# A decoder layer on one core: the up projections in Strassen's form with seven products

## The chip, the cores and the metric

The kernel runs on one core of a Trainium2 chip. The metric is the device time of one execution in microseconds (us).

## The reference

One decoder layer on x (512 rows, width 1024), all float32. Four sub-layers, each with a norm ahead and a norm behind:

```python
h = h + 0.5 * rmsnorm(swiglu(rmsnorm(h, g_pre), w_gu, w_down), g_post)     # first feed-forward layer
h = h + rmsnorm(hybrid_mixer(rmsnorm(h, g_pre), ...), g_post)
h = h + rmsnorm(memory_cross_attention(...), g_post)
h = h + 0.5 * rmsnorm(swiglu(rmsnorm(h, g_pre), w_gu, w_down), g_post)     # second

def swiglu(x, w_gu, w_down):          # w_gu 1024 x 5632, w_down 2816 x 1024
    gate, up = jnp.split(x @ w_gu, 2, axis=-1)
    return (jax.nn.silu(gate) * up) @ w_down
```

The change concerns `x @ w_gu` of both feed-forward layers, the norm ahead of them, and how the product of gate and up reaches the down projection.

## The kernel before

Float32 products are made from three matmuls: every operand is split into a rounded part (hi, type fp32r) and the rest (lo), and `three` (lines 1402, 1403, 1406) issues hi x hi, lo x hi and hi x lo into one accumulation in PSUM.

Weights come through a ring of 4 slots, `raw`, of 1024 columns each (512 KB, two DMAs on SP's queue, line 477). For each block ACT copies `raw` into `w_hi` (L622), POOL subtracts `w_hi` from `raw` into `w_lo`, which lies over `raw` (L566), and PE uses both; `w_used` frees the slot. POOL does nothing else of weight. All blocks of all sub-layers go through this one ring in one order.

An up stage works on groups of four column tiles (two of gate, two of up, 128 columns each) for all 512 tokens: four blocks of two 128-row chunks of the weights each, 4 banks of PSUM, two groups of banks in turn. The activations are in `xh` and `xl`, chunk by chunk, transposed from the raw h; the norm's factor for a row is applied behind the projection, as `rinv` (L1087, L1088). Then Silu on ACT (L728), the product (L1094), `mid_hi` (L731) and `mid_lo` (L1100), for each group as it comes. Eleven groups; the first is issued singly, the rest in a loop of two.

The down stage takes 22 blocks of 128 rows of `w_down`; for each PE issues 8 output tiles (4 token tiles x 2 halves of 512 columns) x 3 matmuls. In the last two blocks it finishes tile after tile; ACT squares each tile (L674), DVE weighs it with the gain (L1044) and adds it to h (L1055, `finished`), while PE transposes h for the next sub-layer (L1451, `turn_half`) between its last tiles.

At the start PE transposes raw x (L1946) as its four tiles land; ACT and DVE make `xh` and `xl` (L634, L995), and DVE splits the first three weight blocks. POOL makes constants first (ident, ones, and, L574 to L589, `w_small`, `causal32`, a mask, `reset`, `sel32`). The small loads for the mixer follow the first four weight blocks in SP's queue.

Before the second up stage, the memory sub-layer's output projection goes through the ring (8 blocks), with the same ending by tiles; `opening_pair` then starts with the first 256 tokens as soon as they are transposed.

Engines run their instructions in order; between engines there are only semaphores.

Of the kernel before, what the change touches and what calls it, by code (L numbers as in the profile page):

```python
# [35 lines left out]
P = 128  # L36
# [34 lines left out]
B_UP1 = 0  # L71
B_DOWN1 = B_UP1 + FG * KB
# [13 lines left out]
B_UP2 = B_MO + DC  # L86
B_DOWN2 = B_UP2 + FG * KB
B_END = B_DOWN2 + FC
OUT_FIRST = (B_DOWN1, B_OUT, B_MO, B_DOWN2)
OUT_END = (B_IN, B_KV, B_UP2, B_END)  # L90


GAINS = ("ffn1_g_pre", "mix_g_pre", "mem_g_pre", "mem_g_kv", "ffn2_g_pre")
POSTS = ("ffn1_g_post", "mix_g_post", "mem_g_post", "ffn2_g_post")
G_PRE = (0, 8, 16, 32)
G_KV = 24
G_BA = 40
G_GLA = 42
G_ROWS = 46
GAIN_AT = (TC - 1) * P  # L100
# [10 lines left out]
STAT_BANK = (6, 2, 4, 6)  # L111
# [17 lines left out]
RINV = (1, 2, 2, 3)  # L129
# [36 lines left out]
N_CONSTS = 15  # L166
# [4 lines left out]
def build(nc, a, out):  # L171
    ctx = ExitStack()
    with ctx:
# [22 lines left out]
        xl = sb("xl", [P, DC, SEQ], F32R)  # L196
        row_at = top[0]
        g_row = sb("g_row", [P, D])
        raw_at = top[0]
        raw = sb("raw", [P, SLOTS, BW])  # L200
        w_lo = sb("w_lo", [P, SLOTS, BW], F32R, at=raw_at)
        w_hi = sb("w_hi", [P, SLOTS, BW], F32R)
        tmp = sb("tmp", [P, 4, SEQ])
        sq_at = top[0]
# [34 lines left out]
        mid_hi = sb("mid_hi", [P, FC, SEQ], F32R, at=shared)  # L239
        mid_lo = sb("mid_lo", [P, FC, SEQ], F32R, at=shared + 44 * kib)  # L240

        gain_rows = sb("gain_rows", [G_ROWS, P], at=shared + 16 * kib)

# [26 lines left out]
        causal32 = sb("causal32", [P, 3, P], at=shared + 98 * kib)  # L270
        reset = sb("reset", [P, SEQ], at=shared + 100 * kib)
# [20 lines left out]
        bank = [ctx.enter_context(nc.psum_tensor(f"bank{i}", [P, SEQ], F32)) for i in range(8)]  # L292
# [18 lines left out]

        xh_ready = sem("xh_ready")
# [7 lines left out]
        gate_scaled = sem("gate_scaled")  # L320
        up_scaled = sem("up_scaled")
# [79 lines left out]

        def at_turn(i, step, n):

            return n if i is None else i * step + n
# [8 lines left out]
        def x_count(s, c, half=1):  # L413

            return 2 * DC * s - DC + DC * half + c + 1 if s else c + 1
# [50 lines left out]
        def _(sp):  # L466
            def fetch(n, srcs, i=None, step=0):

                if n >= SLOTS:
                    sp.wait_ge(w_used, at_turn(i, step, n - SLOTS + 1))  # L470
                for piece, src in enumerate(srcs):
                    dst = raw[:, n % SLOTS, :]
# [6 lines left out]
            def up_cols(w, k, col):  # L479

                return [w[2 * k * P:(2 * k + 2) * P, bass.ds(col + u * FF, 2 * P)].rearrange(
                    "(k p) n -> p k n", p=P) for u in range(2)]
# [9 lines left out]
            def small_loads():  # L492
                post_row(0)
                sp.dma_start(b_f[:, :], a["mix_b_f"].rearrange("l (h o) -> (l h) o", o=1)).then_inc(small_landed, 16)
                sp.dma_start(w_a2[32:48, :], a["mix_w_a2"][0]).then_inc(small_landed, 16)
                sp.wait_ge(consts, 5)
# [11 lines left out]
            def swiglu_loads(w_gu, w_down, up, down, also=None):  # L508
                for k in range(KB):
                    fetch(up + k, up_cols(w_gu, k, 0))  # L510
                if also:
                    also()
                with sp.Fori(0, FG // 2) as i:
                    for k in range(2 * KB):
                        fetch(up + KB + k, up_cols(w_gu, k % KB, i * (4 * P) + (1 + k // KB) * 2 * P),
                              i, 2 * KB)
                for k in range(2):
                    fetch(down + k, row(w_down, k * P))
                with sp.Fori(0, (FC - 2) // 4) as i:
                    for k in range(4):  # L520
                        fetch(down + 2 + k, row(w_down, i * (4 * P) + (2 + k) * P), i, 4)
# [3 lines left out]
            swiglu_loads(a["ffn1_w_gu"][0], a["ffn1_w_down"][0], B_UP1, B_DOWN1, small_loads)  # L525
# [15 lines left out]
            for n in range(B_MO, B_UP2):  # L541
                fetch(n, row(a["mem_w_o"][0], (n - B_MO) * P))
            swiglu_loads(a["ffn2_w_gu"][0], a["ffn2_w_down"][0], B_UP2, B_DOWN2)
# [11 lines left out]
        def _(gp):  # L555
# [7 lines left out]
            def split(n, i=None):  # L563

                gp.wait_ge(hi_ready, at_turn(i, SLOTS, n + 1))
                gp.tensor_tensor(w_lo[:, n % SLOTS, :], raw[:, n % SLOTS, :],  # L566
                                 w_hi[:, n % SLOTS, :].bitcast(F32), ALU.subtract).then_inc(lo_ready, 1)
# [6 lines left out]
            const(gp.memset(w_small[:, :, :], 0.0))  # L574
# [7 lines left out]
            const(gp.memset(gla_mask[0:CHUNK, CHUNK:P], 0.0))  # L582

            const(gp.memset(reset[:, :], 1.0))
# [7 lines left out]
            gp.wait_ge(lo_ready, LEAD)  # L592
            split(3)
# [1398 lines left out]
```

## Time and profile before

| | us |
|---|---|
| median of 3 runs | 1197.01 |
| lowest, highest | 1194.49, 1197.28 |
| span of the profiled execution | 1195.5 |
| PE busy in it | 1164.9 |

The profile is of one execution; its time beyond the span is not given, the median of the runs is 1.5 us above the span. Engines: PE is TensorE, DVE VectorE, ACT ScalarE, POOL GpSimd, SP SyncE. A matmul's duration in the profile is longer than the distance to the next one, since they are pipelined: the cost of one is the distance between starts.

### The profile page before, as it was taken

Reading aid. Unit: us, or ns where it says so; the run is one execution under the profiler, and the core shown is the slowest. Engines: PE = TensorE matmul, PEld = TensorE weight load, DVE = VectorE, ACT = ScalarE, POOL = GpSimd, SP = SyncE. Lnnn points to the kernel's source line nnn. Section 1 sums busy time; section 2 is a strip of 40 time slices with the busy share of each in tenths; the row PEclk is TensorE's granted clock in tenths of the full one; section 3 lists DMA queues with packets and bytes.
Section 4 is the critical chain, followed back from the end, with each engine's and each line's share of the span. In section 5 each row is a group of like instructions: output and inputs, shape, how many; then the busy total and the mean of one; then the engine's idle time right before and its main releaser. Section 6 shows DMA issues by size and latency. Waiting matters only on the chain.

```text
span 1195.5 us, 14983 instructions
## 1 busy us (share of the span) xinstructions
PE 1164.9 (97%) x5565; PEld 965.6 (81%) x5565; DVE 349.9 (29%) x713; ACT 446.0 (37%) x728; POOL 473.2 (40%) x216
## 2 busy tenths in 40 slices
PE   8999999999999999999899999799999999999998
PEld 6888888888888778787778988578888888888886
DVE  3131221310006274655545114516113122130003
ACT  5232232332125455454535544425423223231213
POOL 2334344354443532222224754123434435435441
PEclk9999999999999999999999999899999999999999
DMA  5233333322222222111223442022323232323232
GB/s 198 88 98 96 96 97 95 98 97 98 93 101 72 81 95 72 53 53 46 79 71 114 159 136 86 18 71 71 106 88 105 88 105 88 105 88 106 88 105 107
DMA packets 83835, 110.91 MB, mean 93 GB/s; under 512 B 8718, under 2 KB 53836, under 8 KB 83788
## 3 DMA queue, kind: packets, MB, share of 16 engines
q1 hardware_dynamic: 83696, 110.24, 28.5%
q8 instruction: 32, 0.52, 0.2%
q14 instruction: 15, 0.12, 0.0%
q10 hardware_dynamic: 92, 0.02, 0.0%
HBM read 108.14 MB, written 2.10 MB: 92 GB/s over the span
## 4 chain that ended last, share of the span: by engine, by line
PE 68%; issue 19%; POOL 8%; DVE 3%; ACT 1%; DMA 0%; POOLq 0%; DVEq 0%; ACTq 0%
PE bank L1402 22%; PE bank L1403 22%; PE bank L1406 22%; POOL w_lo L566 8%; DVE h L1055 1%; PE bank L1946 0%; DVE bank L1044 0%; ACT w_hi L622 0%; DMA h<-in_x 0%; POOL q_lo L604 0%; POOL q_hi L604 0%; DVE tmp L1044 0%; DVE pt_lo L1175 0%; DVE xl L1004 0%; DVE f_ms L1042 0%
## 5 line engine op out<-in xcount | busy, mean ns | idle before, releaser
L566 POOL TENSOR_TENSOR w_lo<-raw,w_hi 128x1024 fp32r<-128x1024 f32 x193 | 462.0, 2404 | 700.5 <-ACT w_hi L622 687.4
L1402 PE MATMUL bank<-xh,w_hi 128*128 128x512 f32 (+1 forms) x920 | 353.4, 384 | 2.5 <-DVE xl L1004 1.2
L1403 PE MATMUL bank<-xh,w_lo 128*128 128x512 f32 (+1 forms) x920 | 351.9, 383 | 0.0
L1406 PE MATMUL bank<-xl,w_hi 128*128 128x512 f32 (+1 forms) x920 | 351.9, 383 | 0.0
L622 ACT ACTIVATE w_hi<-raw 128x1024 fp32r<-128x1024 f32 x196 | 204.9, 1057 | 361.3 <-DMA raw<-in_ffn_w_down 167.9
L1402 PEld LDWEIGHTS bank<-xh,w_hi 128*128 128x128 f32 x920 | 173.1, 188 | 37.4 <-issue 2.7
L1406 PEld LDWEIGHTS bank<-xl,w_hi 128*128 128x128 f32 x920 | 173.2, 188 | 34.0
L1403 PEld LDWEIGHTS bank<-xh,w_lo 128*128 128x128 f32 x920 | 173.2, 188 | 32.1
L1402 PE MATMUL bank<-w_hi,mid_hi 128*128 128x512 f32 x352 | 137.3, 390 | 0.0
L1406 PE MATMUL bank<-w_lo,mid_hi 128*128 128x512 f32 x352 | 137.0, 389 | 0.0
L1403 PE MATMUL bank<-w_hi,mid_lo 128*128 128x512 f32 x352 | 137.0, 389 | 0.0
L1087 DVE TENSOR_TENSOR tmp<-bank,rinv 128x512 f32<-128x512 f32 x44 | 30.2, 686 | 348.3 <-PE bank L1406 328.3
L728 ACT ACTIVATE tmp<-tmp 128x512 f32<-128x512 f32 x44 | 27.9, 633 | 151.9 <-DVE tmp L1087 151.9
L1402 PEld LDWEIGHTS bank<-w_hi,mid_hi 128*128 128x128 f32 x352 | 66.1, 188 | 14.3 <-DVE tmp L1088 0.6
L1406 PEld LDWEIGHTS bank<-w_lo,mid_hi 128*128 128x128 f32 x352 | 66.1, 188 | 13.9
L1403 PEld LDWEIGHTS bank<-w_hi,mid_lo 128*128 128x128 f32 x352 | 66.1, 188 | 13.4
L1402 PE MATMUL bank<-w_hi,xh 128*128 128x512 f32 x160 | 62.7, 392 | 0.2 <-DVE tmp L1248 0.2
L1406 PE MATMUL bank<-w_lo,xh 128*128 128x512 f32 x160 | 62.4, 390 | 0.0
L1403 PE MATMUL bank<-w_hi,xl 128*128 128x512 f32 x160 | 62.4, 390 | 0.0
L1044 DVE SCALAR_TENSOR_TENSOR bank<-bank,g_row 128x512 f32<-128x512 f32 x20 | 13.8, 692 | 152.0 <-ACT sq L674 152.0
L1175 DVE TENSOR_TENSOR pt_lo<-bank,pt_hi 128x256 fp32r<-128x256 f32 (+3 forms) x48 | 22.5, 468 | 60.4 <-ACT pt_hi L855 60.2
L1044 DVE SCALAR_TENSOR_TENSOR tmp<-bank,g_row 128x512 f32<-128x512 f32 x12 | 8.1, 683 | 105.8 <-ACT sq L674 105.8
(229 smaller groups left out, 1198.0 us busy)
## 6 DMA issues: line engine op xcount, KB each, us to landing
raw<-in_ffn_w_gu SPq DMA_DIRECT2D x176, 256.0 KB, 2.9
raw<-in_ffn_w_down SPq DMA_DIRECT2D x88, 256.0 KB, 2.8
raw<-in_mix_w_in SPq DMA_DIRECT2D x48, 256.0 KB, 2.8
raw<-in_mem_w_kv SPq DMA_DIRECT2D x32, 256.0 KB, 3.1
raw<-in_mix_w_out SPq DMA_DIRECT2D x16, 256.0 KB, 2.9
raw<-in_mem_w_q SPq DMA_DIRECT2D x16, 256.0 KB, 2.8
raw<-in_mem_w_o SPq DMA_DIRECT2D x16, 256.0 KB, 3.0
h<-in_x SPq DMA_DIRECT2D x4, 512.0 KB, 5.4
```

Of the source, the lines that this page charges most:

```text
L566: gp.tensor_tensor(w_lo[:, n % SLOTS, :], raw[:, n % SLOTS, :], w_hi[:, n % SLOTS, :].bitcast(F32), ALU.subtract).then_inc(lo_ready, 1)
L622: act.activation(w_hi[:, n % SLOTS, :], raw[:, n % SLOTS, :], ACT.Copy).then_inc(hi_ready, 1)
L728: act.activation(tmp[:, pair, :], tmp[:, pair, :], ACT.Silu).then_inc(silu_done, 1)
L1044: dve.scalar_tensor_tensor(out=weighted_at(n)[:, :], in0=out_bank(s, n)[:, :], scalar=POST_SCALE[s], in1=g_row[:, cols], op0=ALU.mult, op1 ...
L1055: dve.scalar_tensor_tensor(out=h[:, t, cols], in0=weighted_at(n)[:, :], scalar=f_rinv[:, r], in1=h[:, t, cols], op0=ALU.mult, op1=ALU.add) ...
L1087: dve.tensor_tensor(tmp[:, pair, :], b[pair][:, :], rinv[:, :], ALU.mult).then_inc(gate_scaled, 1)
L1175: dve.tensor_tensor(pt_lo[:, js, i * P:(i + 1) * P], p_bank(phase, k - late)[:, 0:nk * P].rearrange("p (j n) -> p j n", n=P), pt_hi[:, js, ...
L1402: pe.matmul(dst, w[0], x[0], start=start, stop=False, skip_group_check=loose)
L1403: pe.matmul(dst, w[1], x[0], start=False, stop=False, skip_group_check=loose)
L1406: return pe.matmul(dst, w[0], x[1], start=False, stop=stop, skip_group_check=loose)
```

## The change

For a pair of one gate and one up column tile, the weights are four operands of 512 rows x 128 columns, with the tokens in halves of 256. Strassen's form (Winograd's variant) makes the 2 x 2 block product from seven products instead of eight, with four sums of weight operands, four mixes of activations and seven additions of results.

- **Slots.** A slot (`u_raw`, `u_los`, `u_his`) holds half a unit: 8 planes of 256 columns, four loaded (512 KB, two DMAs with rows of 128 columns = 512 bytes) and four made by DVE (`up_sums`). Seven are split: ACT copies three, then four; POOL subtracts three, then four (`up_split`), in place over the raw planes, after all four sums. There are four slots in a ring of their own; two lie where the down weights' ring lies.
- **Norm ahead.** Rows are squared, normalised with the gain (`norm_rows`: one instruction of 1024 columns), mixed (`mix_rows`, 4 instructions of 512 columns for each pair of token tiles: DVE for both pairs in the first layer, POOL for one and DVE for the other in the second), transposed by PE (`turn_operands`), and split. `rinv` is gone there.
- **PE.** `part_products`: each half unit gives 7 products x 2 chunks x 3 matmuls of 256 columns. 22 units, 44 half units a layer; the first four are issued in pieces, as operands come; the others in a loop of four half units.
- **Evacuation.** ACT copies one product; DVE makes four additions from PSUM, ACT Silu, DVE the product into `mid` (unsplit). `mid_hi` and `mid_lo` are made during the down stage.
- **Order.** In the second layer three slots are fetched ahead, two of them during the memory sub-layer's output projection. POOL's constants for the mixer are made after the first layer's up stage, and the small loads are issued there.

```diff
+PRODUCTS = ((A11, "x", B11, 0), (A12, "x", B21, 1), (S4, "x", B22, 2), (A22, "t", T4, 3),
+            (S1, "t", T1, 4), (S2, "t", T2, 5), (S3, "t", T3, 6))
...
+        u_at = (pair_at[0], shared + 44 * kib, shared + 59 * kib, pair_at[1])
+        u_raw = [sb(f"u_raw{i}", [P, 8, Q], at=u_at[i]) for i in range(4)]
+        u_los = [sb(f"u_lo{i}", [P, 7, Q], F32R, at=u_at[i] + 4 * Q) for i in range(4)]
+        u_his = [sb(f"u_hi{i}", [P, 7, Q], F32R, at=u_at[i] + 32 * Q) for i in range(4)]
...
+            def up_split(s, m, i=None):
+                slot, n = u_slot(s, m), ahead(s, m)
+                gp.wait_ge(u_sum, at_turn(i, 4 * SLOTS, 4 * n + 4))
+                for part, ops in enumerate((slice(0, PLAIN), slice(PLAIN, 7))):
+                    gp.wait_ge(u_hi, at_turn(i, 2 * SLOTS, 2 * n + part + 1))
+                    gp.tensor_tensor(u_los[slot][:, ops, :], u_raw[slot][:, ops.start + 1:ops.stop + 1, :],
+                                     u_his[slot][:, ops, :].bitcast(F32), ALU.subtract).then_inc(u_lo, 1)
...
+            up_splits(0)
+            gp.wait_ge(u_used, UB)
             const(gp.memset(w_small[:, :, :], 0.0))
             const(gp.memset(causal32[:, :, :], 0.0))
...
+            def up_round(s, m, i=None):
+                slot, n = u_slot(s, m), ahead(s, m)
+                act.wait_ge(u_landed[slot], at_turn(i, LAND, LAND * (n // SLOTS + 1)))
+                act.activation(u_his[slot][:, 0:PLAIN, :], u_raw[slot][:, 1:PLAIN + 1, :], ACT.Copy).then_inc(u_hi, 1)
+                act.wait_ge(u_sum, at_turn(i, 4 * SLOTS, 4 * n + 4))
+                act.activation(u_his[slot][:, PLAIN:7, :], u_raw[slot][:, PLAIN + 1:8, :], ACT.Copy).then_inc(u_hi, 1)
...
+            def up_sums(s, m, i=None):
+                slot, n = u_slot(s, m), ahead(s, m)
+                dve.wait_ge(u_landed[slot], at_turn(i, LAND, LAND * (n // SLOTS + 1)))
+                a21, a22, a11, a12, s1, s2, s3, s4 = (u_raw[slot][:, k, :] for k in range(8))
+                dve.tensor_tensor(s1, a21, a22, ALU.add).then_inc(u_sum, 1)
+                dve.tensor_tensor(s3, a11, a21, ALU.subtract).then_inc(u_sum, 1)
+                dve.wait_ge(u_sum, at_turn(i, 4 * SLOTS, 4 * n + 1))
+                dve.tensor_tensor(s2, s1, a11, ALU.subtract).then_inc(u_sum, 1)
+                dve.wait_ge(u_sum, at_turn(i, 4 * SLOTS, 4 * n + 3))
+                dve.tensor_tensor(s4, a12, s2, ALU.subtract).then_inc(u_sum, 1)
...
+            def norm_rows(s, t):
+                dve.reciprocal(rinv_tok[:, t:t + 1], root_tok[:, t:t + 1]).then_inc(n_inv, 1)
+                dve.scalar_tensor_tensor(out=xn[:, t, :, :, :].rearrange("p a b n -> p (a b n)"), in0=h[:, t, :],
+                                         scalar=rinv_tok[:, t:t + 1], in1=g_pre[:, :], op0=ALU.mult,
+                                         op1=ALU.mult).then_inc(normed_x, 1)
...
+                with dve.Fori(0, (UB - SLOTS) // SLOTS) as i:
                     for g in range(2):
-                        group(1 + g, i)
+                        up_sums(s, SLOTS + 2 * g, i)
+                        unit(g, i)
+                        up_sums(s, SLOTS + 2 * g + 1, i)
+                        product(g, i)
...
+            def part_products(s, m, which, i=None):
+                for p in which:
+                    op, where, x_op, at = PRODUCTS[p]
+                    pe.wait_ge(u_lo, at_turn(i, 2 * SLOTS, 2 * n + (1 if op < PLAIN else 2)))
+                    x = x_operand(where, x_op)
+                    dst = unit_psum(u)[:, at, :]
+                    for j in range(2):
+                        kp, cols = 2 * half + j, slice(j * P, (j + 1) * P)
+                        last = three(dst, (hi[:, op, cols], lo[:, op, cols]), (x[0][:, kp, :], x[1][:, kp, :]),
+                                     half == j == 0 and at % 2 == 0, half == j == 1, True)
...
+                for m in range(2):
+                    part_products(s, m, (0, 1))
+                turn_operands(s, 2, range(1))
+                turn_operands(s, 3, range(1))
+                part_products(s, 2, (0, 1))
...
+                part_products(s, 2, range(2, len(PRODUCTS))).then_inc(u_used, 1)
+                part_products(s, 3, range(len(PRODUCTS))).then_inc(u_used, 1)
+                with pe.Fori(0, (UB - SLOTS) // SLOTS) as i:
+                    for k in range(SLOTS):
+                        m = SLOTS + k
+                        if k % 2 == 0:
+                            pe.wait_ge(ev_up, at_turn(i, 2, first + k // 2 + 1))
+                        part_products(s, m, range(len(PRODUCTS)), i).then_inc(u_used, 1)
```

## Rows read from the trace of the kernel before

**Rows 1.** The page: busy time, granted clock in 40 slices.

```profile
PE 1164.9 (97%) x5565; PEld 965.6 (81%) x5565; DVE 349.9 (29%) x713; ACT 446.0 (37%) x728; POOL 473.2 (40%) x216
...
PEclk9999999999999999999999999899999999999999
```

**Rows 2.** Windows: stretch, its length, busy us by engine, clock, DMA share, GB/s.

```profile
38.29:255.76 217.47, 217.47 (x960) 180.08 (x960) 49.81 (x80) 65.76 (x81) 95.14 (x40) 1.00 0.31 97
255.76:377.56 121.80, 121.80 (x545) 100.57 (x543) 15.22 (x29) 34.49 (x52) 52.57 (x22) 1.00 0.27 91
826.65:1069.75 243.10, 243.00 (x1128) 203.46 (x1129) 58.25 (x101) 80.26 (x109) 104.75 (x44) 1.00 0.31 97
```

**Rows 3.** Timeline of PE: start us, us, what.

```profile
640.27 0.39 PE L1402 MATMUL bank<-w_hi,xh 128*128 128x512 f32 x1
...
644.35 0.39 PE L1402 MATMUL bank<-w_hi,xh 128*128 128x512 f32 x1
...
650.12 0.28 PE L1402 MATMUL bank<-mem_hi,w_hi 128*128 128x256 f32 x1
...
655.15 0.28 PE L1402 MATMUL bank<-mem_hi,w_hi 128*128 128x256 f32 x1
```

**Rows 4.** By tile and by line: count, duration ns min/median/max, starts.

```profile
L566 POOL TENSOR_TENSOR w_lo<-raw,w_hi x193: 2354/2397/2961, 18.6 to 1173.5; 128x1024 fp32r<-128x1024 f32 x193
...
L1004 DVE SCALAR_TENSOR_TENSOR xl<-bank,gains,xh x48: 474/477/486, 377.1 to 836.5; 128x256 fp32r<-128x256 f32 x48
```

**Rows 5.** Timelines of POOL and DVE, 420 to 448 us.

```profile
419.91 2.52 POOL L566 TENSOR_TENSOR w_lo<-raw,w_hi 128x1024 fp32r<-128x1024 f32 x1 [4.75 <-ACT w_hi L622]
...
420.22 2.76 DVE L1256 TENSOR_TENSOR q_lo<-tmp,q_hi 64x512 fp32r<-64x512 f32 x1
...
422.39 2.84 POOL L566 TENSOR_TENSOR w_lo<-raw,w_hi 128x1024 fp32r<-128x1024 f32 x1
...
437.88 2.40 POOL L566 TENSOR_TENSOR w_lo<-raw,w_hi 128x1024 fp32r<-128x1024 f32 x1 [3.48 <-ACT w_hi L622]
...
437.94 2.88 DVE L1214 TENSOR_TENSOR ls_min<-ls_min,ls_abs 128x512 f32<-128x512 f32 x1
...
447.07 2.96 POOL L566 TENSOR_TENSOR w_lo<-raw,w_hi 128x1024 fp32r<-128x1024 f32 x1 [6.79 <-ACT w_hi L622]
...
447.08 0.69 DVE L1260 TENSOR_TENSOR k_lo<-tmp,k_hi_a 128x512 fp32r<-128x512 f32 x1
```

**Rows 6.** By line L1256 (ns min/median/max), and timelines of DVE and ACT.

```profile
L1256 DVE TENSOR_TENSOR q_lo<-tmp,q_hi x8: 670/687/2760, 415.2 to 420.2; 64x512 fp32r<-64x512 f32 x8
...
84.28 1.28 DVE L1094 TENSOR_TENSOR tmp<-tmp 128x512 f32<-128x512 f32 x2
...
86.23 1.99 ACT L622 ACTIVATE w_hi<-raw 128x1024 fp32r<-128x1024 f32 x2
```

**Rows 7.** Timeline and chain of the start; DMA issues of the up weights.

```profile
2.03 0.42 POOL L574 MEMSET w_small<- 128x384 f32 x1
...
4.64 5.38 PE L1946 MATMUL bank<-ident,h 128*128 128x128 f32 x24 [0.69 <-DMA h<-in_x]
...
5.26 0.53 POOL L589 TENSOR_SCALAR_AFFINE_SELECT sel<-sel 128x8 f32<-128x8 f32 x2
...
10.51 2.35 SPq L498 DMA_DIRECT2D w_small<-in_mix_w_in  x2
...
12.44 0.47 PE L1423 MATMUL bank<-xh,w_hi 128*128 128x512 f32 x1 [1.07 <-ACT w_hi L622]
...
19.08 1.11 ACT L650 ACTIVATE sq<-h 128x1024 f32<-128x1024 f32 x1
...
38.29 0.23 PE bank L1402
...
raw<-in_ffn_w_gu SPq DMA_DIRECT2D x176, 256.0 KB, 2.9
```

**Rows 8.** Timelines of DVE and PE before the second up stage.

```profile
820.54 1.41 DVE L1055 SCALAR_TENSOR_TENSOR h<-bank,f_rinv,h 128x512 f32<-128x512 f32 x2
...
826.65 0.36 PE L1402 MATMUL bank<-xh,w_hi 128*128 128x256 f32 x1 [0.59 <-DVE xl L1004]
```

More of the change, by code:

```diff
@@ L413, in x_count @@
         def x_count(s, c, half=1):
[L415 removed]
+            return 2 * DC * (s - 1) + DC * half + c + 1
         def turn_bank(s, half, c):
@@ L506, in post_row, with pre_row @@
                 sp.dma_start(g_row[:, :], a[POSTS[s]][0].partition_broadcast(P)).then_inc(g_landed, 16)
[L508 to L516, printed above, removed]
+            def pre_row(s):
+                sp.dma_start(g_pre[:, :], a[PRES[s]][0].partition_broadcast(P)).then_inc(g_pre_landed, 16)
@@ new lines, in up_loads, with down_loads @@
+            def up_loads(s, w_gu):
+                with sp.Fori(0, (UB - SLOTS) // SLOTS) as i:
+                    for k in range(SLOTS):
+                        m = SLOTS + k
+                        up_fetch(s, m, w_gu, i * Q + m // 2 * P, i)
+            def down_loads(s, w_down, down, also=None):
+                for k in range(SLOTS):
+                    fetch(down + k, row(w_down, k * P), also=(u_used, UB * (s // 3) + (UB - 2 if k < 2 else UB)))
+                    if k == 1 and also:
+                        also()
@@ L1112, in swiglu @@
                                       ALU.subtract).then_inc(small_lo, 1)
+                for c in range(5 if s == 0 else 3, FC):
+                    mid_low(c)
             def attention(phase):
@@ new lines, in turn_operands @@
+            def turn_operands(s, t, ks):
+                pe.wait_ge(normed_x, TC * (s // 3) + t + 1)
+                for k in ks:
+                    where, op = operands(t)[k]
+                    if where == "t":
+                        pe.wait_ge(mixed_x[t % 2], 4 * (s // 3 + 1))
+                    free = bank_free(s, t, k)
+                    if free:
+                        pe.wait_ge(*free)
+                    for kp in range(KB):
+                        part, cols = kp // 2, slice(kp % 2 * P, (kp % 2 + 1) * P)
+                        src = xn[:, t, part, {B11: 0, B21: 1, B22: 1}[op], cols] if where == "x" else \
+                            x_mix[:, t % 2, op, part, cols]
+                        last = pe.transpose(bank[op_bank(t, k)][:, kp * P:(kp + 1) * P], src, ident[:, :])
+                    last.then_inc(op_turned, 1)
@@ new lines, in bank_free @@
+            def bank_free(s, t, k):
+                if t < 2 or (t, k) in ((2, 0), (2, 4)):
+                    rows = {(0, 0): 2, (0, 1): 2, (1, 0): 4, (1, 1): 4, (2, 0): 6, (2, 4): 8}[t, k]
+                    return (finished, ROWS * 2 + rows) if s else None
+                before = {(3, 0): (0, 1), (2, 1): (1, 0), (2, 2): (1, 1), (2, 3): (3, 0)}.get((t, k), (2, k))
+                return op_lo, split_count(s, *before)
+            def part_products(s, m, which, i=None):
+                slot, u, half, n = u_slot(s, m), m // 2, m % 2, ahead(s, m)
+                hi, lo = u_his[slot], u_los[slot]
+                for p in which:
[7 more added lines that the diff above has]
+                                     half == j == 0 and at % 2 == 0, half == j == 1, True)
+                return last
```

678 lines of the change are left out of this document (444 added, 234 removed).

## The prediction, made before the run

> **What bounds the kernel now.** I read the page first: PE is busy 97% of the span and its granted clock stays at the upper level in nearly every slice [rows 1]. So the kernel is as long as the matmuls it issues. Then the windows of the two up stages and of a down stage: in each PE is busy for the whole window at clock 1.00, while POOL is busy 95.14 of 217.47 us, DVE 49.81 and ACT 65.76 [rows 2]. Nothing but PE limits there. An up stage ends 255.76 (first layer) and 1069.75 us (second) into the span. Then the timeline of PE, for what one matmul costs by its width. From 640.27 to 644.35 lie 18 matmuls 512 wide: 4.08 / 18 = 0.2267 us. From 650.12 to 655.15 lie 42 matmuls 256 wide: 5.03 / 42 = 0.1198 us [rows 3]. Half the width costs 0.120, not 0.113: some 13 ns do not shrink.
>
> **What PE gains.** An up stage now has 22 column pairs x 2 x 8 chunks x 3 = 1056 matmuls 512 wide, 239.4 us. After: 22 units x 7 products x 4 chunks x 3 = 1848 matmuls 256 wide, 221.4 to 221.8 us. PE alone would save 17.6 us in each stage, 35 us in all. I call half a unit (four of eight chunks of one unit, one ring slot) m: 42 matmuls, 42 x 0.12 = 5.04 us. Before, the same work was 24 x 0.2267 = 5.44 us. There are 44 m in a stage, 4 in the lead and 40 in the loop.
>
> **What the operands cost the others, for each m.** POOL now splits 7 operands of 256, in pieces of 768 and 1024 columns, where it split 1024. A piece of 1024 takes 2.40 us [rows 4], so at that rate 1.80 + 2.40 = 4.20 us. The Trainium skill, GPSIMD Engine Reference, "3.1 Elementwise — side-by-side cycle accounting", gives 4497 ns for a 2048-wide tensor_tensor; an estimate from this and our 2.40 puts the slope at 2.05 ns per column and the narrow piece at 1.87, which would add 0.07 us per m; I keep 1.80. DVE makes four sums with both inputs in SBUF. Two 512-wide ones take 1.28 us back to back [rows 6], a pitch of 0.60 at 0.68 each; taking 1.04 ns a column off gives 256-wide ones a pitch of 0.33 and 0.42 each. The fourth waits for the third: 0.66 + 0.42 + 0.04 + 0.42 = 1.54 us. Per unit there are also four adds from PSUM (three 512-wide at about 0.70, as two took 1.41 [rows 8], one at 0.42: 2.5 us with the waits between them), and one product of 512 with both inputs in SBUF, 0.60. ACT rounds at 1.0 us per 1024 [rows 6] and stays under half busy. DMA moves the same bytes in rows of 512 B instead of 1 KB; it is at 0.31 of its engines with 1 KB rows and 0.27 with 2 KB rows [rows 2], so even doubled it is under 0.62: no bound.
>
> **POOL and DVE shut each other out.** By busy time PE would still be the longest: 10.08 us per unit, POOL 8.4, DVE 6.2. But they don't run side by side. The subtraction q_lo, both inputs in SBUF, normally takes 0.687, and 2.76 us when it starts at 420.22 inside a POOL split: it ends at 422.98, 0.55 after that split's end at 422.43. The next split is 2.84 long instead of 2.40, late by the 0.44 in which DVE had its turn. L1214 likewise takes 2.88 us and ends 0.54 after the split of 437.88. The other way round, the split at 447.07 took 2.96, as DVE's k_lo was at work until 447.77 [rows 5, 6]. Operations with one input in PSUM do not suffer: L1004 has 474 to 486 ns in all 48 cases, many of them inside splits [rows 4]. So each of the sums and the product excludes a split for as long as it runs; the adds from PSUM do not. The Trainium skill says so as a rule (SBUF — State Buffer, "Who interferes with whom"): two SBUF inputs contend with a GpSimd instruction that reads SBUF, and the later one waits for the whole of the other. The trace agrees, with its 2.76 and 2.96 us.
>
> **The loop's pace.** POOL may split m only after its four sums, for it writes over what they read. When a split's second piece ends, the waiting first sum ends 0.28 later (0.55 less 0.27 for 256 fewer columns), the other three follow to 1.40, and POOL hears of it some 0.1 later: 1.5 us. The adds of a unit (2.5 us) cover the first piece (1.8), so DVE comes to the next sums in the second piece and gets no gap earlier. Per unit: 2 x (4.20 + 1.5) + 0.6 = 12.0 us, 6.0 per m. PE needs 5.04, and it waits. Bounds: if each DVE turn costs only what a turn took in [rows 5], 0.44 for 512 columns and 0.17 for 256, it is 8.4 + 8 x 0.17 + 0.44 + 0.2 = 10.4, 5.2 per m; with the slower POOL piece and another 0.4 per unit for handing over, 6.3. I take 6.0, as the four sums stand in a chain and POOL has nothing else to do meanwhile.
>
> **The leads.** Before, PE transposed raw x from 4.64 us, began its products at 12.44, and had the work of four m behind it at 38.29 [rows 7]. Now each row tile goes through Square (1.1 us [rows 7]), root, reciprocal and a 1024-wide multiply (about 1.25) before its transposes, and x of 2 MB shares the queue with a 512 KB row of gains and the first slot. I walked it: tiles 0 and 1 are normalised at 10, operands of both halves split at 17.5 (ACT also rounds slot 0 and squares tile 2 in between), m1's first piece at 22, m2's at 29.5; four mixes on each of two tile pairs, 8 x 0.6 us, against m2's splits, until 36.7; then the four mixed operands at about 1.8 us each, with slot 3's sums between. m0 is done at 47.5. Its slot is refilled (issue and landing 4.5: two DMAs, 2.9 each [rows 7]), summed (1.6) and split (4.2) at 57.8; 39 more m follow at 6.0, and PE has 5 of 7 products left after the last piece, 5 x 0.72: the up stage ends at 47.5 + 10.3 + 234 + 3.6 = 295.4 instead of 255.8: +39.6.
>
> The second lead: before, PE ended the memory sub-layer's rows and began up at 826.65 [rows 8]. Now DVE's chain has to finish tile 1 (821.95 [rows 8]), tiles 2 and 3, and their norms; operands 0 and 1 are split at about 834, so PE waits some 8 us. Three slots are fetched early, which hides m0's and m2's splits, but not m1's (its slot frees at about 813, its sums stand behind norms: split from 837). POOL's four mixes (1.2 us each) and DVE's four exclude each other until about 850, the mixed operands follow to 862, m0 is done at 863.5. 863.5 + 10.3 + 234 + 3.6 = 1111.4 instead of 1069.75: +41.7. Bounds of each lead: nothing lost (PE issues its 4 x 5.04 without a gap), or 6 more than walked; I take the walk, as ACT and DVE are in order and each piece is late for a row that I can name.
>
> **Up to down.** In the first layer POOL now builds its late constants only when PE has used the last slot, ahead of the first down split. Before, they took from 2.03 to 5.79, less 0.83 for the mask between: 2.9 us [rows 7]. With the split of 2.40: 2.9 + 0.1 + 2.4 = 5.4 us in which PE has no low weights. The small loads (2.35 us of issue [rows 7]) put slot 2 off to about +10, which two down blocks of 5.4 cover. In the second layer only the last unit's adds are late, 0.3. Rounding and splitting the activations in the down stage costs PE nothing: per 5.44 us block 0.63 on ACT, 0.69 plus a wait of 2.4 at most on DVE.
>
> **Sum.** 39.6 + 5.4 + 41.7 + 0.3 = 87.0 on a span of 1195.5: 1282.5. The median of the runs is 1.5 above the profiled span; 1284.0. All else (mixer, memory, down) is as before; the removed lead transposes and the two spreads of 0.9 us lie inside the leads.
>
> **Rivals.** (A) The hand-over is cheap and the loop runs at its floor, 5.2 per m: 78 x 0.8 = 62 us less, 1222. For it: DVE alternated well at 422.4. Against: there are only two pieces between which to slip for four chained sums. (B) The other side: sums and splits don't meet. POOL is idle 0.84 us of PE's 5.04; it decides if sums and half a product take under 0.84 per m in POOL's way; I count 1.5 + 0.3. Then the loop is PE's: 40 x 0.4 = 16 us gained per stage. With leads about 12 us longer each and 5.7 for the transitions it is 1195, no change; with leads that lose nothing, 1195.5 - 32 + 5.7, about 1171. (C) Worse: waits in the leads make the granted clock fall to its lower level, which doubles matmuls, and the loop takes 6.3: 23 more there and 6 in each lead, 1319. The clock stays up in the windows of [rows 2], where PE never rests, and the short rests of the loop (1 us in 6) are untried there.
>
> **Numbers.** The forecast, exclusive turns with the walked leads, 0.78; A 0.08, C 0.08, B 0.06 (0.04 faster, 0.02 no change). Within the forecast the pace may be 5.7 to 6.2 (-23, +16) and the leads -20 to +12: with both not at their ends together, 1240 to 1312. Down from it lies A, up C, each left out with under a tenth; the low end goes to 1238. A measurement of this kernel can tell 0.3% from no change: faster 0.04, same 0.02, slower 0.94.
>
> **What would show it.** POOL busy near 70% of the loop's windows and PE about 84%, PE's waits put down to w_lo splits; DVE's sums with durations of up to 2.4 + 0.4 us where 0.42 is their own; some 12.0 us from unit to unit; a 5 us gap of PE before the first down block of the first layer. If the sums keep to 0.42 in every case, or units come every 10.1 us, the main step is wrong; if PE's first product is before 15 us, my first lead is.

## The result, and the profile after

The changed kernel takes 1290.36 us (median of 4 runs, 1288.88 to 1291.72), the kernel before 1196.74 in the same session: a ratio of 1.079, 95% interval 1.077 to 1.081. The prediction was 1284.0, range 1238 to 1312. The profiled execution has a span of 1287.4 us against 1195.5, +91.9.

The page of the changed kernel, span, busy time and some of the 40 slices, beside [rows 1]:

```profile
span 1287.4 us, 19403 instructions
...
PE 1172.3 (91%) x7133; PEld 1031.1 (80%) x7133; DVE 852.7 (66%) x1179; ACT 528.5 (41%) x868; POOL 671.0 (52%) x311
...
PE   4799999997999999999899998895899999999998
...
DVE  6599999997442546564545124427599999996443
...
POOL 4277777776444533222224752153477777784441
PEclk9899999998999999999999999996999999999999
```

In the up stages (slices 2 to 9 and 29 to 36) DVE has become the fullest engine, where it was at a quarter. The busy PE is deceptive: it is still shown at nine tenths. The windows of the two loops (stretch, length, busy us by engine, clock, DMA share, GB/s), beside [rows 2]:

```profile
80.93:279.99 199.06, 182.24 (x1429) 173.95 (x1429) 196.70 (x222) 76.39 (x102) 151.20 (x68) 1.00 0.30 88
943.00:1143.00 200.00, 183.22 (x1436) 174.75 (x1434) 197.66 (x222) 76.35 (x102) 152.13 (x69) 1.00 0.31 89
```

A unit is 84 matmuls, so 199.06 x 84 / 1429 = 11.70 us from unit to unit, where PE alone needs 84 x 0.12 = 10.08. POOL is at 76%, DVE at 99%, at the upper clock (1.00 of 2.4 GHz). DVE's own work is far less than that, as its durations show. By line and by tile (count, duration ns min/median/max, starts):

```profile
L1242 DVE TENSOR_TENSOR u_raw<-u_raw x88: 406/2088/2393, 10.6 to 1147.0; 128x256 f32<-128x256 f32 x88
L1389 DVE TENSOR_TENSOR ev<-ev,bank x44: 672/680/687, 58.4 to 1161.9; 128x512 f32<-128x512 f32 x44
L698 POOL TENSOR_TENSOR u_lo<-u_raw,u_hi x176: 1805/2263/3355, 12.3 to 1152.8; 128x768 fp32r<-128x768 f32 x88, 128x1024 fp32r<-128x1024 f32 x88
```

The first sum of a slot, 0.41 us by itself, takes 2.09 in the median. The add with one input in PSUM is twice as wide and never leaves 0.68. One unit on POOL and DVE:

```profile
175.79 4.22 POOL L698 TENSOR_TENSOR u_lo<-u_raw,u_hi 128x768 fp32r<-128x768 f32 x2 [1.25 <-DVE u_raw L1247]
181.59 4.68 POOL L698 TENSOR_TENSOR u_lo<-u_raw,u_hi 128x768 fp32r<-128x768 f32 x2 [1.57 <-DVE u_raw L1247]
...
183.71 2.56 POOL L698 TENSOR_TENSOR u_lo<-u_raw,u_hi 128x1024 fp32r<-128x1024 f32 x1
...
187.50 4.21 POOL L698 TENSOR_TENSOR u_lo<-u_raw,u_hi 128x768 fp32r<-128x768 f32 x2 [1.24 <-DVE u_raw L1247]
...
177.91 2.39 DVE L1242 TENSOR_TENSOR u_raw<-u_raw 128x256 f32<-128x256 f32 x1
180.22 0.41 DVE L1243 TENSOR_TENSOR u_raw<-u_raw 128x256 f32<-128x256 f32 x1
180.56 0.41 DVE L1245 TENSOR_TENSOR u_raw<-u_raw 128x256 f32<-128x256 f32 x1
181.00 0.42 DVE L1247 TENSOR_TENSOR u_raw<-u_raw 128x256 f32<-128x256 f32 x1
181.35 0.69 DVE L1401 TENSOR_TENSOR mid<-ev 128x512 f32 x1
181.95 2.08 DVE L1242 TENSOR_TENSOR u_raw<-u_raw 128x256 f32<-128x256 f32 x1
183.95 2.59 DVE L1243 TENSOR_TENSOR u_raw<-u_raw 128x256 f32<-128x256 f32 x1
```

The sum of 177.91 ends 0.29 after POOL's pair of pieces (175.79 + 4.22 = 180.01); the others follow; POOL comes back at 181.59. From 175.79 to 187.50 are 11.71 us: 4.22 + 1.57 + 4.68 + 1.24. In the second half two things make POOL's pair 4.68 long instead of 4.22. The product of 181.35 is still at work when the first piece begins, and that piece takes 2.16 us instead of 1.86. Then the waiting sum slips in between the two pieces: it ends at 184.03, and the second piece, recorded from 183.71, takes 2.56 instead of 2.41. The turn behind this pair is the shorter one, 1.24.

The lead of the first layer, on PE (first product, transposes of the mixed rows, waits for mixed operands) and on DVE:

```profile
17.44 0.58 PE L1723 MATMUL bank<-xs_hi,u_hi 128*128 128x256 f32 x1 [4.73 <-DVE xs_lo L1281]
...
34.10 1.92 PE L1883 MATMUL bank<-ident,x_mix 128*128 128x128 f32 x16
37.23 0.63 PE L1883 MATMUL bank<-ident,x_mix 128*128 128x128 f32 x4 [1.21 <-DVE xt_lo L1281]
39.27 0.39 PE L1723 MATMUL bank<-xt_hi,u_hi 128*128 128x256 f32 x1 [1.41 <-DVE xt_lo L1281]
43.12 1.09 PE L1883 MATMUL bank<-ident,x_mix 128*128 128x128 f32 x4 [2.89 <-DVE xt_lo L1281]
...
51.99 0.39 PE L1723 MATMUL bank<-xt_hi,u_hi 128*128 128x256 f32 x1 [0.70 <-DVE xt_lo L1281]
...
18.96 2.88 DVE L1257 SCALAR_TENSOR_TENSOR xn<-h,rinv_tok,g_pre 128x1024 f32<-128x1024 f32 x1
21.94 3.20 DVE L1257 SCALAR_TENSOR_TENSOR xn<-h,rinv_tok,g_pre 128x1024 f32<-128x1024 f32 x1
...
29.75 2.74 DVE L1270 TENSOR_TENSOR x_mix<-xn,x_mix 128x512 f32<-128x512 f32 x1
```

Norms (1.28 us by themselves) and mixes (0.69) wait for POOL too. The work of the first four half units, 168 matmuls, is behind PE at 62.16; before, the same work (four blocks, 96 matmuls 512 wide) was at 38.04.

The two transitions from up to down (the first: PE and POOL; the second: DVE):

```profile
301.50 0.77 PE L1723 MATMUL bank<-w_hi,mid_hi_a 128*128 128x512 f32 x1 [6.13 <-POOL w_lo L690]
...
295.44 0.42 POOL L739 MEMSET w_small<- 128x384 f32 x1 [3.97 <-PE bank L1727]
...
298.61 8.34 POOL L690 TENSOR_TENSOR w_lo<-raw,w_hi 128x1024 fp32r<-128x1024 f32 x3 [0.24 <-POOL sel L748]
...
1155.70 6.29 DVE L1407 TENSOR_TENSOR mid_lo<-mid,mid_hi_a 128x512 fp32r<-128x512 f32 x3
```

**Where the 91.9 us are.** First layer: lead 62.16 - 38.04 = +24.1; its loop, up to the end of the up stage at 295.38 (before 255.76), 233.2 against 217.7 = +15.5; the transition +6.1. Up to the second layer +1.1: DVE weighs the memory sub-layer's first tile at 862.42 where it did at 815.60, 46.8 later. Second layer, with these 46.8 taken off: lead +27.2 (its end is 926.02, before 852.03); loop, to 1158.98, +15.2; a gap of 2.5 at 1161.89. Sum 91.7. So more than half of the loss, 51, is in the leads, and 31 in the loops, which have most of the work.

### The profile page after: what moved, and what is told of

Same layout as the page of the kernel before. It is cut to its first block, busy times and chain, and to the rows that moved or that the text cites. A ratio compares the mean times of both kernels' runs of the same rounds, so it can differ in the third digit from the quotient of the medians.

```text
span 1287.4 us, 19403 instructions
## 1 busy us (share of the span) xinstructions
PE 1172.3 (91%) x7133; PEld 1031.1 (80%) x7133; DVE 852.7 (66%) x1179; ACT 528.5 (41%) x868; POOL 671.0 (52%) x311
## 4 chain that ended last, share of the span: by engine, by line
PE 47%; DVE 34%; issue 12%; ACT 4%; POOL 2%; DMA 1%; DVEq 1%; SPq 0%; POOLq 0%; ACTq 0%
PE bank L1723 15%; PE bank L1724 14%; PE bank L1727 14%; DVE u_raw L1242 13%; DVE u_raw L1245 3%; DVE ev L1391 2%; DVE ev L1389 2%; DVE ev L1394 2%; DVE mid L1401 1%; DVE h L1343 1%; DVE xn L1257 1%; PE bank L2047 1%; DVE u_raw L1243 1%; DVE xt_lo L1281 1%; PE bank L1883 1%
## 5 line engine op out<-in xcount | busy, mean ns | idle before, releaser
L698 POOL TENSOR_TENSOR u_lo<-u_raw,u_hi 128x768 fp32r<-128x768 f32 (+1 forms) x176 | 390.1, 2239 | 190.2 <-DVE u_raw L1247 186.9
L690 POOL TENSOR_TENSOR w_lo<-raw,w_hi 128x1024 fp32r<-128x1024 f32 x108 | 262.8, 2437 | 399.7 <-ACT w_hi L787 399.2
L1723 PE MATMUL bank<-xs_hi,u_hi 128*128 128x256 f32 x528 | 165.9, 314 | 55.9 <-POOL u_lo L698 42.4
L1723 PE MATMUL bank<-xt_hi,u_hi 128*128 128x256 f32 x704 | 201.8, 287 | 5.9 <-DVE xt_lo L1281 5.6
L1724 PE MATMUL bank<-xt_hi,u_lo 128*128 128x256 f32 x704 | 200.1, 284 | 0.0
L1727 PE MATMUL bank<-xt_lo,u_hi 128*128 128x256 f32 x704 | 200.0, 284 | 0.0
L1242 DVE TENSOR_TENSOR u_raw<-u_raw 128x256 f32<-128x256 f32 x88 | 178.3, 2026 | 15.8 <-DMA u_raw<-in_ffn_w_gu 15.8
L1724 PE MATMUL bank<-xs_hi,u_lo 128*128 128x256 f32 x528 | 152.6, 289 | 0.0
L1727 PE MATMUL bank<-xs_lo,u_hi 128*128 128x256 f32 x528 | 152.2, 288 | 0.0
L1724 PEld LDWEIGHTS bank<-xt_hi,u_lo 128*128 128x128 f32 x704 | 136.2, 193 | 0.0
L1243 DVE TENSOR_TENSOR u_raw<-u_raw 128x256 f32<-128x256 f32 x88 | 119.3, 1356 | 0.0
```

The costliest lines, as they stand in the source:

```text
L690: gp.tensor_tensor(lo_at(n), raw_at(n), hi_at(n).bitcast(F32), ALU.subtract).then_inc(lo_ready, 1)
L698: gp.tensor_tensor(u_los[slot][:, ops, :], u_raw[slot][:, ops.start + 1:ops.stop + 1, :], u_his[slot][:, ops, :].bitcast(F32), ALU.subtrac ...
L1242: dve.tensor_tensor(s1, a21, a22, ALU.add).then_inc(u_sum, 1)
L1243: dve.tensor_tensor(s3, a11, a21, ALU.subtract).then_inc(u_sum, 1)
L1723: pe.matmul(dst, w[0], x[0], start=start, stop=False, skip_group_check=loose)
L1724: pe.matmul(dst, w[1], x[0], start=False, stop=False, skip_group_check=loose)
```

## The experiments

Times are medians of 4 or 5 runs; ratios are to the kernel before in the same session (1194.9 to 1195.4). "Lead" times are the start of the 169th product.

### Do the sums have to be in POOL's way?

```diff
-                dve.tensor_tensor(s1, a21, a22, ALU.add).then_inc(u_sum, 1)
+                dve.memset(s1, 1.0).then_inc(u_sum, 1)
```

and the same for the other three sums; these are left out.

> The four sums of each half unit are replaced by four DVE memsets of the same 256 columns, so the sums are left out of the computation; number, order and semaphores of DVE's instructions stay, but they read no SBUF. Theory (DVE's two-input sums and POOL's splits exclude each other): the sums run inside the splits, POOL needs 4.2 us per half unit, and PE sets the pace again: 10.1 instead of 11.7 us from unit to unit, POOL's 1024 piece back to 2.40 us; 39 half units x 0.8 x 2 = 62 us less, about 1228, and DVE's busy share falls from 98% to about 60%. Rival (DVE is the bound by its own work, as its 98% of busy time reads, or the chain sums, rounding, split is): a memset takes nearly what a sum takes, the loop stays at 11.3 to 11.7, at most 15 us less.

1225.17 us, ratio 1.025 [1.023, 1.027]. A window of the first layer's loop:

```profile
80.93:250.93 170.00, 170.00 (x1419) 170.00 (x1418) 93.41 (x221) 78.29 (x102) 151.38 (x69) 1.00 0.35 102
```

PE has no idle time, a unit comes every 10.08 us, and POOL needs 151.38 x 10.08 / 170 = 8.98 us for a unit's splits, as before the edit (8.89). So a unit's 1.62 us above PE's pace come from the four sums of each half unit. The fills are shorter too (0.27 us against 0.41), so this run alone does not tell two SBUF inputs from DVE's time; the next pair does. Both leads and the first transition stayed as they were.

### Is it the inputs or the time of DVE's work?

One more DVE instruction for each unit: a fill in the one kernel, an addition of two SBUF inputs in the other.

```diff
+                        dve.memset(sq[:, g, :], 1.0)
```
```diff
+                        dve.tensor_tensor(sq[:, g, :], h[:, 0, 0:SEQ], h[:, 1, 0:SEQ], ALU.add)
```

> One DVE memset of 512 columns more in each unit, behind the unit's adds. Theory (exclusion): it falls into the time in which the next sum waits for POOL's split (2.4 us recorded on that sum for 0.42 of work), so the loop keeps its 11.7 us and the time stays within 2 us of 1290. Rival (DVE bound by its own work): 0.45 us in each of 40 looped units, +18 us.

> The same place, but one DVE add of 512 columns with both inputs in SBUF. Theory (exclusion): it takes a turn between POOL's pieces or ahead of the sums, and POOL is late by 0.45 to 0.6 us for each: 11.7 becomes 12.2 to 12.3 us per unit, +18 to +24 us. Rival (DVE bound by its own work): the same +20 as for the memset, so the pair of runs tells them apart by their difference: 20 us by the theory, near 0 by the rival.

The fill: 1290.95 us, the unit at 11.70 as before. The addition: 1313.89, ratio 1.100 [1.098, 1.102], the unit at 12.29, +0.59, just its own pitch of 0.60. One window of the loop for each kernel (the fill first), and in the kernel with the addition the group of the additions (busy us, mean ns, idle before):

```profile
80.93:250.93 170.00, 155.98 (x1224) 148.99 (x1225) 167.10 (x207) 65.35 (x87) 128.77 (x58) 1.00 0.30 89
...
80.93:250.93 170.00, 150.21 (x1165) 141.86 (x1164) 168.07 (x196) 62.59 (x84) 122.19 (x56) 1.00 0.29 86
...
L1414 DVE TENSOR_TENSOR sq<-h 128x512 f32<-128x512 f32 x14 | 37.0, 2641 | 0.0
```

Although DVE is "busy" 99% of the loop, there is room for a 0.48 us fill, for much of the busy time is waiting inside instructions. An instruction with two SBUF inputs costs its whole pitch here, since POOL stands still for it.

### The splits on DVE

In the loops DVE makes the splits, after the additions and after the product; POOL's loop is gone.

```diff
+                        up_split(s, SLOTS + 2 * g, i)
                         up_sums(s, SLOTS + 2 * g + 1, i)
                         product(g, i)
+                        up_split(s, SLOTS + 2 * g + 1, i)
```

> In the loops DVE makes the splits too (768 and 1024 columns, 0.93 and 1.2 us), POOL none; the leads and the down stage as they were. Theory (exclusion): nothing excludes DVE any more, its own work is 2 x 1.54 + 2.5 + 0.6 + 2 x 2.13 = 10.4 us per unit; the loop runs at 10.4 to 10.8 instead of 11.7: 35 to 50 us less, 1240 to 1255. Rival (DVE is already full at 11.7 us per unit by its own work): 4.3 us more in each unit, 16 us per unit, +170 us.

1226.30 us, ratio 1.026 [1.024, 1.028]: better than expected. The window of the loop, and the splits on DVE (ns min/median/max):

```profile
80.93:250.93 170.00, 170.00 (x1419) 170.00 (x1419) 167.67 (x293) 77.78 (x104) 0.00 (x0) 1.00 0.35 102
...
L1253 DVE TENSOR_TENSOR u_lo<-u_raw,u_hi x160: 949/1084/1221, 61.6 to 1089.1; 128x768 fp32r<-128x768 f32 x80, 128x1024 fp32r<-128x1024 f32 x80
```

DVE does in 0.95 and 1.22 us what POOL does in 1.80 and 2.4, and alone it just keeps up with PE: the loop is PE's, 10.08 us. I had expected DVE to need 10.4 to 10.8, too much: the durations overlap (sums are 0.42 long and start 0.33 apart).

### The order at the transitions

POOL splits two down blocks before it makes its late constants; DVE ends the last unit's additions and product before the second and third `mid_low`.

```diff
             up_splits(0)
+            split(0)
+            split(1)
             gp.wait_ge(u_used, UB)
...
-                for c in range(3):
-                    mid_low(c)
+                mid_low(0)
...
+                for c in (1, 2):
+                    mid_low(c)
```

> Only the order at the end of the up stages is changed: POOL splits the first two down blocks ahead of its late constants, and DVE evacuates the last unit ahead of the second and third subtraction of the activations. Theory (the 6.13 us gap of PE before the first layer's down stage is the constants, 2.9, and one split, 2.4; the 2.53 us gap in the second is the last unit's adds behind three subtractions that wait for POOL's splits): the first gap falls to 0 to 1 us, the second to about 0.5; 6 to 8 us less, about 1283. Rival (PE waits there for the down weights or for the last unit itself): at most 2 us less.

1281.99 us, ratio 1.072 [1.071, 1.074]. Both gaps fell to 0.29 us: PE ends the up products at 295.87 and goes on without a wait. In the first layer a smaller wait for the down weights' low parts comes later instead:

```profile
295.87 0.40 PE L1728 MATMUL bank<-w_hi,mid_hi_a 128*128 128x512 f32 x1
...
308.58 0.47 PE L1728 MATMUL bank<-w_hi,mid_hi_a 128*128 128x512 f32 x1 [1.06 <-POOL w_lo L690]
```

The two gaps give back 8.1 us (6.13 + 2.53, less 0.58), the later wait takes 1.1. The profiled spans differ by 6.7 us, the medians by 8.4. This and the splits on DVE together:

> DVE's splits in the loops together with the new order at the ends. If the two causes are independent: 64 us and what the order gave in the first layer (about 5.5), with little in the second, where the gap is already 0.44 + 0.56 without POOL's splits: 1218 to 1221. It stays slower than the kernel before by about 25 us, all of it in the two leads.

1218.01 us, ratio 1.019 [1.018, 1.020], the fastest of all versions; still 1.9% slower than the kernel before. Its loops gain 2 x 20 x (10.89 - 10.08) = 32 us on before. So its leads must lose more than that; they end at 62.60 and 888.55.

### The leads: mixes, clock, order

First the mixes, replaced by fills in the changed kernel (they are left out).

> The mixes of the normalised rows (8 instructions of 512 columns in each lead, 4 of them on POOL in the second) become memsets, so the mixes are left out of the computation. Theory (the leads are a chain on DVE and ACT, in which the mixes stand with their turns against POOL): first lead 8.6 us of mixes become 3.9, second 6.1 become about 2; 7 to 10 us less, about 1281. Rival (the leads wait for x, the weights or PE's own products at the lower clock): under 2 us.

1285.10 us, 5.3 less (4.6 in the profiled spans). The second lead, from its first product to the 169th, became 41.1 us long instead of 45.4, which is 4.3 of it; the first didn't gain (62.51 against 62.16). Its DVE was through with the mixes at 32.9 instead of 36.5, but PE came to their transposes only at 34.7: 50 of the lead's products follow each other in 0.213 us instead of 0.12, the lower of the clock's levels, after rests of PE of 2.9 to 4.7 us. The windows of both leads of the changed kernel show a granted clock of 0.76 and 0.80 of the upper level:

```profile
25.00:53.00 28.00, 17.38 (x104) 15.82 (x105) 17.99 (x28) 9.79 (x14) 8.71 (x4) 0.76 0.00 1
860.00:920.00 60.00, 40.62 (x224) 35.64 (x223) 36.80 (x58) 24.28 (x52) 20.05 (x11) 0.80 0.09 26
```

Two kernels, on e7_splits_and_order, keep PE at work in its rests with float32 products of ones: one with three in each lead (two ahead of the first pieces, one ahead of the mixed ones), one with seven in the first lead, sized to its rests:

```diff
+                if s == 0:
+                    warm_up(bank[4], 4)
                 operand_ready(1, 1)
...
                 turn_operands(s, 3, range(1))
+                if s == 0:
+                    warm_up(bank[0], 3)
```

> The kernel with DVE's splits and the new order, and three matmuls of ones in each lead where PE waits (two ahead of the first products, one ahead of the first mixed operands), which give nothing to the result. If the lower clock lengthens the leads' chain: the first products of the first layer come at 0.12 us instead of 0.21, and each lead ends 1 to 4 us earlier, 2 to 8 us less than the version without them. If the chain is ACT's and DVE's alone: no change within 1 us, or 1 to 2 more where a filler ends late.

> The kernel of e7_splits_and_order with PE kept at work where it rests in the first lead: four float32 products of ones (about 0.7 to 1.4 us each) before the first pieces and three behind the transposes of the third and fourth row tile. In e7_splits_and_order 50 of the lead's products follow each other in 0.213 us instead of 0.12: 4.7 us. Theory clock (the rests of PE in the lead bring the clock down, and that lengthens the lead): more of these products at 0.12; those from 29.3 to 34.6 us are in the path, 2.3 us less, 1215.5 to 1216. Rival order (the lead is bound by what PE waits for, not by its pace): no change, 1218, whatever the clock.

The short filler: 1219.60 us, and the first products still at 0.213 (56 slow ones in the first lead; in the second 33 instead of 47, and that lead 0.8 us shorter). The long one: 1219.04, ratio 1.020 [1.018, 1.021], no gain either. But here the clock did rise: 14 slow products instead of 50. PE now reached the transposes of the mixed rows early and waited for DVE's last mix of the first pair:

```profile
34.37 1.94 PE L1898 MATMUL bank<-ident,x_mix 128*128 128x128 f32 x16 [1.11 <-DVE x_mix L1284]
```

So in the first lead the clock by itself costs nothing: it falls where PE has time. Neither do the mixes there; in the second lead they cost 4.3 us, and a long filler was not tried there. In the first lead the two limits end within half a microsecond of each other, and taking away either shows the other. Together:

> The kernel of e9_long_fill with the activations' mixes replaced by fills of a constant (the mixes are left out; the mixed operands are wrong). Apart, the two edits did nothing in the first lead: with the fills for mixes PE, at its half clock, reached the transposes of the mixed rows only at 34.6; with the filler PE was there at 33.3 and waited 1.1 for DVE's last mix. Theory two limits (DVE's chain and PE's slow products end within half a microsecond of each other): together they let the transposes begin at about 33.3, and the first lead ends 1.0 to 1.5 us before the 62.30 of e9_long_fill; the second lead gains the 4.3 us that the mixes cost there before; 1213 to 1214. Rival (something else, the split of the third slot or the hand-over between PE, ACT and DVE, ends there too): the first lead stays at 62.0 to 62.6.

1214.16 us, ratio 1.015 [1.012, 1.017]; the transposes of the mixed rows begin at 32.90, and the first lead ends at 61.02, 1.3 us earlier, as expected. The 168th product starts 2.0 us earlier (60.20 instead of 62.18), but then PE waits for the low parts of the refilled first slot:

```profile
61.02 0.39 PE L1738 MATMUL bank<-xs_hi,u_hi 128*128 128x256 f32 x1 [0.54 <-DVE u_lo L1257]
```

For the second lead I had expected 4.3 us and got 3.3.

Then POOL's splits of the four lead slots (kernel e9_long_fill, splits replaced by fills with zero, left out):

```diff
-                    gp.tensor_tensor(u_los[slot][:, ops, :], u_raw[slot][:, ops.start + 1:ops.stop + 1, :],
-                                     u_his[slot][:, ops, :].bitcast(F32), ALU.subtract).then_inc(u_lo, 1)
+                    gp.memset(u_los[slot][:, ops, :].bitcast(F32), 0.0).then_inc(u_lo, 1)
```

> The kernel of e9_long_fill with POOL's splits of the four lead slots replaced by fills with zero (these splits are left out, in both layers; the low parts of the lead's weights are missing). It says what POOL's splits cost the leads, by their own length and by shutting DVE out. DVE's norms of 2.88 and 3.20 us and mixes of 1.90 and 2.74 should fall to their own 1.28 and 0.69, 6.6 us less in DVE's chain, which is in the path to the transposes of the mixed rows (34.4 in e9_long_fill, so about 28 to 29). Theory exclusion in the leads: first lead 5 to 6.5 us shorter (56 to 57.5 instead of 62.30), second 3 to 6; 1208 to 1211. Rival (PE's order and the turns of PE, ACT and DVE over the banks set the leads): under 2 us in each, 1215 to 1218.

1209.86 us, ratio 1.012 [1.011, 1.014]. The norms are back to 1.28 us each and PE reaches the mixed rows 6.6 us earlier:

```profile
19.10 1.28 DVE L1267 SCALAR_TENSOR_TENSOR xn<-h,rinv_tok,g_pre 128x1024 f32<-128x1024 f32 x1
...
20.50 1.28 DVE L1267 SCALAR_TENSOR_TENSOR xn<-h,rinv_tok,g_pre 128x1024 f32<-128x1024 f32 x1
...
27.80 1.91 PE L1897 MATMUL bank<-ident,x_mix 128*128 128x128 f32 x16
...
45.74 0.38 PE L1737 MATMUL bank<-xt_hi,u_hi 128*128 128x256 f32 x1 [0.71 <-DVE xt_lo L1291]
```

The first lead ends at 55.91, 6.4 us earlier, and the second 3.5 us earlier beyond that, as the theory of exclusion expected. The edit takes away two things at once: POOL's fills don't hold DVE up, and they are shorter than the splits (0.74 and 0.95 us against 1.80 and 2.39), so PE's first pieces are ready earlier too. The durations speak for the first: the two norms and the two mixes that had waited are 3.5 and 3.3 us shorter, and PE had been waiting for the last mix of that pair. From the first transposes of mixed rows to the products of the last mixed operand, however, it is 17.9 us here as in the changed kernel (27.80 to 45.74; 34.10 to 51.99). That stretch is a chain over PE, ACT and DVE, which pass each mixed operand on through two banks. One try at it, on e7_splits_and_order: the fourth slot's sums and roundings, which stand behind the first mixed operand, were moved behind the third. The expectation counts one operand more, and calls it the fourth; `k` runs from 1 to 4 there, and the last mixed operand, `k == 4`, still stands behind the slot's work:

```diff
-                    if k == 1:
+                    if k == 3:
                         up_sums(s, 3)
```

> The kernel of e7_splits_and_order, with the fourth slot's sums (DVE) and roundings (ACT) moved behind the fourth mixed operand instead of the second, in both leads. In e7_splits_and_order ACT rounds the fourth slot from 40.77 and so copies the next mixed operand at 41.73, 2.9 us in which PE rests before its transposes at 43.18. Theory order (in-order queues in the leads: work that is not yet needed stands ahead of what is): 2 to 3 us less in each lead, 1212 to 1214. Rival: the turn-taking of PE, ACT and DVE over two banks for each mixed operand is the limit, or the fourth slot comes late at the lead's end: within 1 us of 1218.

1219.52 us, ratio 1.019 [1.018, 1.021]: no gain. The transposes that stood at 43.18 in e7_splits_and_order came at 40.92, as expected, and the rest that PE had there came later, behind the slot's second rounding. The window shows PE just after that rest:

```profile
40.92 1.05 PE L1898 MATMUL bank<-ident,x_mix 128*128 128x128 f32 x4
...
47.66 1.06 ACT L796 ACTIVATE u_hi<-u_raw 128x1024 fp32r<-128x1024 f32 x1 [1.49 <-DVE u_raw L1248]
...
50.07 1.09 PE L1898 MATMUL bank<-ident,x_mix 128*128 128x128 f32 x4 [2.87 <-DVE xt_lo L1292]
...
50.81:56.30 5.49, 5.36 (x25) 5.06 (x24) 0.69 (x1) 0.98 (x2) 1.02 (x1) 0.50 0.08 24
```

The work of one slot (1.9 us on ACT, 1.5 on DVE, in a chain) makes the same rest of PE behind the first mixed operand (2.89) and behind the third (2.87). The first lead even ended later, at 64.45 instead of 62.60. Here the lower clock does cost time: the rest now stands right before PE's long run of products, of which 20 follow each other in 0.213 us at a granted clock of 0.50; in e7_splits_and_order, from the same product (50.77) on, there are two such. 18 x 0.093 = 1.7 us is nearly all of the 1.85. So the rival that expected no gain fits better than the theory, though the time lies 1.5 us above 1218 and not within 1. Not tested is the slot's work behind the last mixed operand, or ahead of the first; that it has to cost 2.9 us somewhere is not shown.

## Why the prediction was right

**The loop.** Right in its mechanism, a little high in its size: 11.70 us per unit against 12.0. The terms were 2 x 4.20 for POOL's pieces, 2 x 1.5 for the sums' turns, 0.6 for the product. Measured: POOL's pairs 4.22 + 4.68 = 8.90, the turns 1.57 + 1.24 = 2.81. In one half of each unit the first sum slips in between POOL's pieces, which I had excluded for both; together with the product it costs POOL 0.50, not 0.6, and shortens the turn behind by 0.3. Of the signs that I had named, POOL's share came as 76% for 70% and PE's as 92% for 84%: PE's busy time counts the tails by which its records overlap, so its share understates its rests. The fills in place of sums and the additional fill show that an instruction without SBUF inputs does not wait (10.08 and 11.70 us per unit), the additional sum shows the lock (+0.59). The Trainium skill, SBUF — State Buffer, "Who interferes with whom", also has this half of the rule: a DVE instruction with at most one SBUF input, outside its two-port modes, does not contend. The trace agrees here too: the addition with one input in SBUF and one in PSUM (L1389) never leaves 0.68 us.

**The rivals.** A (10.4 us per unit, a cheap hand-over) and B (PE's pace) are excluded by 11.70. B's premise is right, though: without exclusion the loop is PE's, 10.08 us, and gains 16 us per layer on before. C was half right: the clock did fall, in the leads only, and giving it back in the first was worth nothing; it stayed at 1.00 in the loop with 0.8 us of rest in each half unit.

**The leads.** First products as predicted: 17.44 (17.5), and 880.63 - 46.8 = 833.8 (834). Then my walk was too short: m0 is done at 53.2 (its slot's next DMA is issued at 53.16) instead of 47.5, in the second layer at 870.2 (917.01 - 46.8) instead of 863.5. DVE was through with the mixes in time, at 36.5 for 36.7. The step that failed comes behind: from there to the end of m0 I had allowed 10.8 us, with the mixed operands "at about 1.8 us each" and slot 3's sums between, and it took 16.7. The four took 17.9 us from their first transposes on, 4.5 each, as PE's transposes for the second token pair wait until the banks of the first have been copied and split, and a slot's work stands in between. The refill of m0's slot took 9.7 us, as predicted (10.3). m0's second pieces were split at 62.90 where I had 57.8: 5.1 late; and the 39 half units and the tail behind took 232.5 us instead of 237.6: 5.1 short. The two errors cancel, so the up stage ended at 295.38 (predicted 295.4), and the second at 1158.98 - 46.8 = 1112.2 (1111.4). The end is exact by chance; the terms are good to 5 to 7 us each.

**The transitions.** First 6.13 against 5.4. Second 2.5 against 0.3: I had seen the last unit's additions as late, but not that three `mid_low` stand before them in DVE's queue and wait for POOL's splits of the down weights: 6.29 us for three instructions whose width and inputs are those of the product, 0.69 undisturbed (L1401).

**The sum.** Predicted 39.6 + 5.4 + 41.7 + 0.3 = 87.0; measured 39.6 + 6.1 + 42.4 + 2.5 and 1.1 between the layers, 91.7. The difference of the medians, 6.4 us, is the transitions (2.9), the second up stage (0.7), the middle (1.1), and 1.5 us by which this median stands farther above its span (3.0 for 1.5); 0.2 has no place.

**What stays open.** A lead without the 17.9 us chain was not built: by my count it needs more banks than are free, which no run tested. In e12_long_fill_no_lead_splits, with the loops at PE's pace, both gaps under 1.6 us and no exclusion in the first lead, that lead is still 55.91 - 38.04 = 17.9 us longer than before, more than the 16 us that its loop gains. That seven products lose here even without the exclusion is shown for this order of the lead, not for every order.

## What to carry to other kernels

An operation that saves on the limiting engine is paid where its operands are prepared: count for each engine pair which instructions can't run side by side, not each engine's busy time. A share of 99% can be half waiting (per unit DVE was busy for 11.6 us without the splits, of which 6.2 are its own work by the prediction's count, and for 9.9 with them), and the test is to add one instruction of each kind and see which moves the time. Price a gain per unit of a loop against what the new form costs once per stage: 20 units at 0.8 us do not pay for an 18 us chain before the first.

## What the runs showed that I had not expected

- `scalar_tensor_tensor` with two SBUF inputs waits for POOL like `tensor_tensor`: 2.88 and 3.20 us for 1.28, and 1.28 again in the first lead when POOL only fills.
- POOL's narrow pieces are proportional to their width: 1.805 us for 768 columns against 2.39 for 1024.
- Two limits in the first lead, of different kinds (a lower clock on PE, DVE's chain), ended within 0.5 us of each other; each experiment on one alone gave nothing, and both together 1.3 us.
- From 17.4 to 23 us the windows show a clock of 1.00 though products follow each other in 0.213 us, the pitch that goes with 0.50 at 50.81 in e10_fourth_slot_later; the pitch tells the clock there, the record doesn't.
- PE's rest of 2.9 us, moved to just before its long run of products, cost 1.7 us more in slow products.
- Seven float32 products of ones in PE's rests brought the slow products of the first lead from 50 to 14; three in each lead left them at 56 there, and brought those of the second from 47 to 33.
